# A state-space stage whose TensorE reads the entering states straight from the two state arrays, by row halves, instead of from copies

## The chip, the cores and the metric

The kernel runs on one core of one Trainium2 chip. The metric is device time of one execution in microseconds (us); lower is better. The median of three runs of the kernel before is 2295.76 us (2292.45 to 2296.31).

## The reference, cut to what matters

The program is a two-layer encoder: one layer of dilated attention, one bidirectional diagonal state-space layer, and a final norm, on 1024 prompt and 256 sample tokens. Only the state-space layer is touched. Of it, this is what the changed stage computes:

```python
def _ssm_direction(u, a_re, a_im, log_step, b_re, b_im, c_re, c_im):
    """One forward-in-position S5 scan. u: (B, S, G, Cg) float32; a: (G, P); log_step: (G,);
    b: (G, P, Cg); c: (G, Cg, P). Returns Re(C h): (B, S, G, Cg)."""
...
    def step(carry, uc):
        h0r, h0i = carry
        bu_re = jnp.einsum('btgc,gpc->btgp', uc, bb_re)
        bu_im = jnp.einsum('btgc,gpc->btgp', uc, bb_im)
        _, _, hr, hi = lax.associative_scan(_complex_affine_combine, (ar_full, ai_full, bu_re, bu_im), axis=1)
        hr = hr + pw_re * h0r[:, None] - pw_im * h0i[:, None]
        hi = hi + pw_re * h0i[:, None] + pw_im * h0r[:, None]
        y = jnp.einsum('btgp,gcp->btgc', hr, c_re) - jnp.einsum('btgp,gcp->btgc', hi, c_im)
        return (hr[:, -1], hi[:, -1]), y
...
def _ssm_mixer(hn, w_in, a_re, a_im, log_step, b_re, b_im, c_re, c_im, d, w_glu, b_glu, w_out):
...
    y = (y_fwd + y_bwd).reshape(bsz, s, SSM_WIDTH) + d.astype(f32) * uf
    gl = jax.nn.gelu(y)
    y = gl * jax.nn.sigmoid(gl @ w_glu.astype(f32) + b_glu.astype(f32))
```

There are 64 groups of 16 channels with 64 states in each direction. `y_fwd` comes from a scan forward in position, `y_bwd` from the same scan over the flipped sequence, flipped back.

## The kernel before

The program runs five stages one after another: attention, the combination of its three groups, the output projection with the norm, the state-space stage (`ssm_stage`) and the closing stage (gate, output product, final norm). A barrier stands between two stages.

`ssm_stage` cuts the 1280 tokens into 160 chunks of 8 (`NC = 160`: 128 of the prompt, 32 of the sample). Chunks are taken in pairs, so there are 80 pairs (`PAIRS_ALL`, 64 of the prompt). Rows 0 to 63 of every state tile hold the forward states, rows 64 to 127 the backward ones. In its first half TensorE projects the tokens (L158 to L160, three products for each pair of split operands), gets from each chunk the state that leaves it (L1936), and builds the kernels of a chunk (`kernels`). VectorE scans over the pairs of chunks. Two arrays then hold, for each group, the state that enters each chunk: `states_first` (`first[rows, g, ri]`, 80 values in a row) for one chunk of each pair and `states_ends` (`ends[rows, :, g, ri]`, 80 values that stand 128 elements apart) for the other. The backward rows stand in reversed order.

The late half, which the change is about, goes through the 64 groups in their order. VectorE's `complete(q)` finishes the states of four groups at a time (a quarter, `QG = 4`; four operations at L1485, L1486, L1490, L1492 by `carry_over`) and counts `whole`. Then the entering states of these four groups are copied into one of two buffers `en`, in the order of the chunks: the forward rows by GpSimd (two copies, L1851 and L1852), the backward rows by ScalarE (`entering`, four copies at L1764; for the first quarter VectorE does it, L1914). The buffers are called `front_entering_first` and `front_entering` in the profile.

TensorE does three products for each group, all over the full 128 rows and all 160 chunks, and sums them in one bank of `front_states_ps`:

```python
                o = ps[:, g % 4, 0:NC]
                pe.matmul(o, late_m[b % SETS][:, j], late_u[b % SETS][:, j], start=True, stop=False)
...
                for ri in range(2):
                    last = pe.matmul(o, late_operand(b, ri, j), en[(g // QG) % 2][:, g % QG, ri],
                                     start=False, stop=(ri == 1))
```

The first (L1985) is the chunk's own part, the other two (L1994) the real and imaginary parts of the entering state. All are float32, and the profile shows each float32 product as two loads of the stationary operand and two MATMUL records. ScalarE turns the sum into `front_y` by a GELU (L1821); eight groups make a block, which is stored by ScalarE's queue (L1824) or by SP (`y_store`, L1675). SP also loads the operands of a block four blocks ahead (`late_load`). Between the groups ScalarE rounds two weight tiles (`g_split`) and two finished blocks (`v_split`, L1781, ahead of groups 55 and 61).

The order is written out by hand on each engine; counting semaphores tie the engines: `whole` (VectorE), `en_fwd` and `en_bwd` (GpSimd and ScalarE), `y_done` (TensorE's three products of a group), `y_out` (ScalarE's GELU, which frees one of four banks).

## Time and profile before

| what | value |
|---|---|
| median of three runs | 2295.76 us |
| the profiled execution, its own time | 2295.14 us |
| its span in the trace | 2293.3 us |
| TensorE, busy over the span | 2195.4 us (96%), 13834 MATMUL records |
| VectorE, ScalarE, GpSimd busy | 1113.3, 813.9, 900.0 us |
| start of the late half on TensorE (first L1985) | 1975.24 us |
| end of its last GELU | 2052.14 us |
| first product of the closing stage | 2056.41 us |

The profile is one execution on the hardware. A row of the timeline gives start and length of merged neighbouring instructions of one kind; MATMUL records overlap, so what a product costs is read from the distance of the starts, not from a record's length. PEld is TensorE's load of the stationary operand. "128\*64" is the size of the stationary operand: rows by columns. The granted clock is the share of TensorE's upper level (2.4 GHz).

### The profile page before, as it was taken

The numbers are of one execution on the slowest core, as the hardware profiler recorded it, in microseconds if no ns is written. First come the engines' busy times: TensorE is split into PE (matmuls) and PEld (weight loads), VectorE is DVE, ScalarE is ACT, GpSimd is POOL, SyncE is SP. The second block draws the span as 40 slices with busy tenths as digits, with TensorE's granted clock in tenths as the row PEclk, the third lists the DMA queues.
The fourth block names the chain that finished last, engine by engine and source line by source line (L and its number), as shares of the span: only waits on it lengthen the run. The fifth ranks groups of instructions, "written<-read, shape, count | busy, mean of one in ns | idle before, by whom it ended". The sixth has DMA issues, their size and how long they took to land. (4 is left out here: it accounts for less than half of the span.)

```text
span 2293.3 us, 36242 instructions
## 1 busy us (share of the span) xinstructions
PE 2195.4 (96%) x13834; PEld 1833.3 (80%) x13834; DVE 1113.3 (49%) x2486; ACT 813.9 (35%) x2092; POOL 900.0 (39%) x1326
## 2 busy tenths in 40 slices
PE   7899999999999999999999997987999999979998
PEld 7688888888888888888888886775888887868886
DVE  6333333334444444443343333435537789986633
ACT  5233333333333333333333334223223332564221
POOL 5666666666666666662211110323001112441200
PEclk9899999999999999999999999998999999989999
DMA  5122222222222222223222214886435568875443
GB/s 190 51 74 86 86 81 80 81 81 80 84 84 85 85 86 85 86 86 102 79 63 79 67 53 141 285 289 232 137 102 165 172 181 227 316 224 193 160 150 110
DMA packets 146428, 292.34 MB, mean 127 GB/s; under 512 B 32976, under 2 KB 86864, under 8 KB 143184
## 3 DMA queue, kind: packets, MB, share of 16 engines
q1 hardware_dynamic: 145824, 288.06, 39.6%
q8 instruction: 110, 1.80, 0.3%
q10 hardware_dynamic: 432, 1.97, 0.2%
q14 instruction: 62, 0.51, 0.1%
HBM read 173.74 MB, written 84.77 MB: 113 GB/s over the span
## 5 line engine op out<-in xcount | busy, mean ns | idle before, releaser
L923 PE MATMUL pj<-hT_hi,w_hi 128*128 128x512 f32 (+1 forms) x1704 | 608.3, 357 | 2.2
L923 PE MATMUL pj<-hT_hi,w_lo 128*128 128x512 f32 (+1 forms) x1704 | 607.3, 356 | 0.0
L923 PE MATMUL pj<-hT_lo,w_hi 128*128 128x512 f32 (+1 forms) x1704 | 606.2, 356 | 0.0
L595 POOL TENSOR_TENSOR att_sw<-att_sw,att_rope 128x1280 f32<-128x1280 f32 x47 | 198.5, 4223 | 542.3 <-DMA att_sw<-att_t 542.2
L923 PEld LDWEIGHTS pj<-hT_hi,w_hi 128*128 128x128 f32 x1704 | 322.3, 189 | 51.0 <-issue 4.7
L923 PEld LDWEIGHTS pj<-hT_lo,w_hi 128*128 128x128 f32 x1704 | 322.4, 189 | 44.3
L923 PEld LDWEIGHTS pj<-hT_hi,w_lo 128*128 128x128 f32 x1704 | 322.2, 189 | 43.1
L640 ACT ACTIVATE att_pr<-att_pr,att_stats 128x128 f32<-128x128 f32 (+2 forms) x480 | 213.1, 448 | 273.5 <-DVE att_stats L769 273.5
L678 ACT COPY att_t<-pj 128x512 f32<-128x512 f32 (+1 forms) x210 | 105.0, 507 | 292.3 <-PE pj L923 285.0
L567 POOL TENSOR_TENSOR att_prod<-att_power,att_ab 128x128 f32<-128x128 f32 x416 | 162.4, 422 | 8.4
L795 DVE TENSOR_TENSOR att_t<-att_t,att_rope 128x1280 f32<-128x1280 f32 x48 | 71.6, 1493 | 192.7 <-DMA att_sw<-att_t 185.0
L742 DVE TENSOR_TENSOR w_lo<-w_raw,w_hi 128x1024 fp32r<-128x1024 f32 x71 | 91.8, 1293 | 136.2 <-ACT w_hi L608 136.2
L660 ACT COPY att_o<-att_po 128x256 f32<-128x256 f32 x120 | 64.2, 535 | 255.8 <-PE att_po L889 255.5
L787 DVE COPY att_pt<-att_tr 128x256 f32<-128x256 f32 (+1 forms) x96 | 35.8, 414 | 244.7 <-PE att_tr L875 244.5
L807 DVE TENSOR_TENSOR att_qk<-att_t,att_sw 128x256 f32<-128x256 f32 (+1 forms) x79 | 104.3, 1355 | 83.8 <-POOL att_sw L595 73.4
L769 DVE CUSTOM_DVE_ANT_0 att_pr<-att_sc,att_mask 128x128 f32<-128x128 f32 (+2 forms) x480 | 141.5, 350 | 0.8 <-PE att_sc L863 0.8
L158 PE MATMUL front_pj<-hidden_hi,gate_hi 128*128 128x512 f32 (+1 forms) x384 | 141.0, 367 | 0.4 <-PEq L142 0.4
L781 DVE COPY att_pt<-att_tr 128x512 f32<-128x512 f32 (+1 forms) x72 | 62.6, 869 | 157.7 <-PE att_tr L875 157.3
L159 PE MATMUL front_pj<-hidden_lo,gate_hi 128*128 128x512 f32 (+1 forms) x384 | 137.3, 358 | 0.0
L160 PE MATMUL front_pj<-hidden_hi,gate_lo 128*128 128x512 f32 (+1 forms) x384 | 137.3, 357 | 0.0
L889 PE MATMUL att_po<-att_pt,att_val 128*64 128x128 f32 (+1 forms) x1536 | 122.3, 285 | 0.8 <-DVE att_pt L781 0.8
L863 PE MATMUL att_sc<-att_qk 64*128 64x128 f32 (+2 forms) x960 | 111.7, 351 | 10.2 <-DVE att_qk L807 10.2
(314 smaller groups left out, 4086.2 us busy)
## 6 DMA issues: line engine op xcount, KB each, us to landing
w_raw<-in_w_att_dram SPq DMA_DIRECT2D x72, 512.0 KB, 3.6
att_sw<-att_t SPq DMA_DIRECT2D x188, 160.0 KB, 3.8
o_scratch<-att_o SPq DMA_DIRECT2D x24, 640.0 KB, 5.5
comb_o<-o_scratch SPq DMA_DIRECT2D x24, 640.0 KB, 6.8
placed_f<-att_place SPq DMA_DIRECT2D x8, 1024.0 KB, 4.5
e_scratch<-att_place SPq DMA_DIRECT2D x8, 1024.0 KB, 4.5
comb_fpre<-placed_f SPq DMA_DIRECT2D x16, 512.0 KB, 6.0
f_scratch<-comb_ft SPq DMA_DIRECT2D x16, 512.0 KB, 3.7
```

Of the source, the lines that this page charges most:

```text
L158: pe.matmul(out, lh, rh, start=first, stop=False)
L159: pe.matmul(out, lh, rl, start=False, stop=False)
L160: return pe.matmul(out, ll, rh, start=False, stop=last)
L567: pool.tensor_tensor(prod[:, j], old[:, x], y, ALU.mult).then_inc(pool_step, 1)
L595: pool.tensor_tensor(turn_half(n), turn_half(n), rope[:, 1], ALU.mult).then_inc(sin_done, 1)
L640: act.activation(pr[:, b, h, 0:w], pr[:, b, h, 0:w], ACT.Exp, bias=st[:, g % 2, i, head, 0:1], scale=-1.0, accum_out=st[:, g % 2, i, head, ...
L678: act.copy(dst, src).then_inc(chunk_out, 1)
L769: dve.tensor_tensor_reduce(pr[:, b, h, 0:w], sc[:, h, 256 * b:256 * b + w], mask[:, a:a + w], -SCALE, 3e38, ALU.add, ALU.min, st[:, g % 2, ...
L807: last = dve.tensor_tensor(out, a, b, ALU.add)
L863: last = pe.matmul(sc[:, h, 256 * b:256 * b + w], qk[rows, unit % 2, Q_TILE, i * P:(i + 1) * P], qk[rows, unit % 2, K_TILE, k0:k0 + w], st ...
L889: last = pe.matmul(po[cols, b * P:(b + 1) * P], val[0:k, unit % 2, blk, cols], pt[0:k, b, h, q * P:(q + 1) * P], start=(q == 0), stop=(q = ...
L923: last = pe.matmul(pj[:, c % 3, 0:n], w[:, which, kt], h[:, kt, lo:lo + n], start=(r == 0), stop=(r == CHUNK_MMS - 1))
```

## The change

The copies into `en` are gone, with both buffers, GpSimd's part of the late half and VectorE's copies for the first quarter. TensorE reads `states_ends` and `states_first` themselves. For each part (real, imaginary) and each array (`h`, the chunk's place in its pair) it does one product of rows 0 to 63 into the group's bank `o`, every second column, and one of rows 64 to 127 into another bank `r` (one of the projection's four banks `front_pj`). The backward result in `r` is still in reversed order: ScalarE copies it into `back` with the columns turned (`turn_back`, two copies, prompt and sample), and TensorE adds it to `o` by a product with a unit matrix (`join`), two groups later (`BACK_AHEAD = 2`). SP loads the unit matrix at the stage's start.

```diff
+        back = m.sb("backward", [P, SETS, NC])
+        ident = m.sb("ident", [P, P])
...
             sp.dma_start(dec[:], decay_scratch).then_inc(dec_in, 16)
+            sp.dma_start(ident[:], ident_d).then_inc(ident_in, 16)
...
-        def entering(act, q):
-
-            g = slice(QG * q, QG * q + QG)
-            act.wait_ge(whole, 4 * (q + 1))
-            if q >= 2:
-                act.wait_ge(y_done, QG * (q - 1))
-            for dst, src in backward(q):
-                act.copy(dst, src).then_inc(en_bwd, 1)
...
+            def turn_back(g):
+                act.wait_ge(back_done, g + 1)
+                if g >= SETS:
+                    act.wait_ge(y_done, g - SETS + 1)
+                for lo, hi in ((0, PC), (PC, NC)):
+                    act.copy(back[:, g % SETS, lo:hi], pj[:, g % 4, lo:hi][:, ::-1]).then_inc(back_out, 1)
...
-                if g % QG == 0 and g // QG + 1 < HALVES:
-                    entering(act, g // QG + 1)
+                if g == 0:
+                    for ahead in range(BACK_AHEAD):
+                        turn_back(ahead)
+                if g + BACK_AHEAD < SG:
+                    turn_back(g + BACK_AHEAD)
                 act.wait_ge(y_done, g + 1)
...
-            for q in range(HALVES):
-                if q == 1:
-                    pool.wait_ge(done, 3 * NT - MIXED)
-                if q >= 2:
-                    pool.wait_ge(y_done, QG * (q - 1))
-                pool.wait_ge(whole, 4 * (q + 1))
-                g = slice(QG * q, QG * q + QG)
-                dst = en[q % 2][0:64].rearrange("p g r (j h) -> p h g r j", h=2)
-                pool.tensor_copy(dst[:, 0], ends[0:64, :, g].rearrange("p c g r -> p g r c")).then_inc(en_fwd, 1)
-                pool.tensor_copy(dst[:, 1], first[0:64, g]).then_inc(en_fwd, 1)
...
+            def join(g):
+                pe.wait_ge(back_out, 2 * (g + 1))
+                pe.matmul(ps[:, g % 4, 0:NC], ident[:], back[:, g % SETS], start=False, stop=True).then_inc(y_done, 1)
+
...
+                if g == 0:
+                    pe.wait_ge(ident_in, 16)
+                    pe.wait_ge(out, 3 * NT)
+                    pe.wait_ge(step, 4 * (PAIRS_P - 2) + 2)
                 if g % QG == 0:
-                    q = g // QG
-                    pe.wait_ge(en_fwd, 2 * (q + 1))
-                    if q == 0:
-                        pe.wait_ge(en_first, 4)
-                    else:
-                        pe.wait_ge(en_bwd, 4 * q)
+                    pe.wait_ge(whole, 4 * (g // QG + 1))
+                if g >= 4:
+                    pe.wait_ge(back_out, 2 * (g - 3))
+                r = pj[:, g % 4, 0:NC]
                 for ri in range(2):
-                    last = pe.matmul(o, late_operand(b, ri, j), en[(g // QG) % 2][:, g % QG, ri],
-                                     start=False, stop=(ri == 1))
-                last.then_inc(y_done, 1)
+                    e = late_operand(b, ri, j)
+                    for h in range(2):
+                        for rows, dst in ((slice(0, 64), o), (slice(64, P), r)):
+                            src = first[rows, g, ri] if h else ends[rows, :, g, ri]
+                            last = pe.matmul(dst[:, h::2], e[rows], src, start=(dst is r and (ri, h) == (0, 0)), stop=(dst is r and (ri, h) == (1, 1)))
+                last.then_inc(back_done, 1)
+                if g >= BACK_AHEAD:
+                    join(g - BACK_AHEAD)
+            for g in range(SG - BACK_AHEAD, SG):
+                join(g)
```

On TensorE, in the middle of the late half, two groups stood like this before (`front_m` is the chunk's own operand, `front_e` that of the entering states):

```order
L1985 MATMUL front_states_ps<-front_u_late_18393,front_m_18394 128x160
L1994 MATMUL front_states_ps<-front_entering_first,front_e_18392 128x160 x2
L1985 MATMUL front_states_ps<-front_u_late_18393,front_m_18394 128x160
L1994 MATMUL front_states_ps<-front_entering_first,front_e_18392 128x160 x2
L1985 MATMUL front_states_ps<-front_u_late_18393,front_m_18394 128x160
L1994 MATMUL front_states_ps<-front_entering,front_e_18392 128x160 x2
```

One group of the changed kernel, with the unit product (L1958) of the group two before it behind its own products:

```order
L1969 MATMUL front_states_ps<-front_u_late_18393,front_m_18394 128x160
L1984 MATMUL front_states_ps<-states_ends,front_e_18392 128x80
L1984 MATMUL front_pj<-states_ends,front_e_18392 128x80
L1984 MATMUL front_states_ps<-states_first,front_e_18392 128x80
L1984 MATMUL front_pj<-states_first,front_e_18392 128x80
L1984 MATMUL front_states_ps<-states_ends,front_e_18392 128x80
L1984 MATMUL front_pj<-states_ends,front_e_18392 128x80
L1984 MATMUL front_states_ps<-states_first,front_e_18392 128x80
L1984 MATMUL front_pj<-states_first,front_e_18392 128x80
L1958 MATMUL front_states_ps<-front_backward,front_ident 128x160
```

Three products a group have become ten; eight of them take half the rows and half the columns, in pairs of neighbours with different rows and different banks, and two take all 128 rows.

On ScalarE, at the start of the late half, before (each L1764 is a copy into the entering buffers of four groups):

```order
L1821 ACT_TABLE_LOAD
L1821 ACTIVATE front_y<-front_states_ps 128x160 x4
L1764 COPY front_entering_first<-states_first 64x8x64
L1764 COPY front_entering_first<-states_ends 64x8x64
L1764 COPY front_entering_first<-states_first 64x8x16
L1764 COPY front_entering_first<-states_ends 64x8x16
```

and in the changed kernel (L1773 is `turn_back`, L1815 the GELU):

```order
L1773 COPY front_backward<-front_pj 128x32
L1815 ACT_TABLE_LOAD
L1815 ACTIVATE front_y<-front_states_ps 128x160
L1773 COPY front_backward<-front_pj 128x128
L1773 COPY front_backward<-front_pj 128x32
L1815 ACTIVATE front_y<-front_states_ps 128x160
```

Four copies for four groups have become two for each group, out of a bank that TensorE has just filled.

## Rows read from the trace of the kernel before

**Rows 1.** Windows of the late half: busy time by engine, granted clock, DMA share, GB/s.
```profile
1975.24:2052.14 76.90, 61.00 (x386) 57.19 (x384) 74.67 (x51) 56.48 (x130) 51.67 (x30) 0.93 0.87 288
2005.00:2010.00 5.00, 3.18 (x22) 2.73 (x21) 4.93 (x5) 3.50 (x9) 3.34 (x3) 1.00 1.03 419
2010.00:2015.00 5.00, 3.23 (x16) 2.74 (x16) 4.95 (x4) 2.50 (x8) 3.46 (x2) 0.85 1.02 417
```

**Rows 2.** Timeline of TensorE in the late half: start, length, line, operation, count.
```profile
2033.27 0.43 PE L1985 MATMUL front_states_ps<-front_u_late,front_m 128*128 128x160 f32 x2
2033.54 0.71 PE L1994 MATMUL front_states_ps<-front_entering_first,front_e 128*128 128x160 f32 x4
2034.08 0.43 PE L1985 MATMUL front_states_ps<-front_u_late,front_m 128*128 128x160 f32 x2
...
2014.74 0.74 PE L1985 MATMUL front_states_ps<-front_ub,front_m 128*128 128x160 f32 x2
...
2016.34 0.72 PE L1985 MATMUL front_states_ps<-front_ub,front_m 128*128 128x160 f32 x2
```

**Rows 3.** Waits from 1975.24 to 2056.5: who for whom, total, times, longest.
```profile
PE front_states_ps L1985 <- ACT front_y L1821: 9.6, 6, 5.3
...
PE front_states_ps L1994 <- POOL front_entering L1852: 2.4, 3, 1.0
```

**Rows 4.** Timelines of VectorE, 1960.5 to 1974.4 and 2003.5 to 2016.
```profile
1964.91 1.31 DVE L1485 TENSOR_TENSOR front_pair_tmp<-states_ends,front_decay 128x640 f32<-128x640 f32 x1
...
1969.07 1.30 DVE L1485 TENSOR_TENSOR front_pair_tmp<-states_ends,front_decay 128x640 f32<-128x640 f32 x1
...
2003.87 1.29 DVE L1485 TENSOR_TENSOR front_pair_tmp<-states_ends,front_decay 128x640 f32<-128x640 f32 x1
...
2009.45 1.30 DVE L1485 TENSOR_TENSOR front_pair_tmp<-states_ends,front_decay 128x640 f32<-128x640 f32 x1
```

**Rows 5.** Timelines of TensorE (PE, PEld) in the attention stage, in narrow windows about 1002.
```profile
1001.77 0.28 PE L889 MATMUL att_po<-att_pt,att_val 128*64 128x128 f32 x2
...
1001.98 0.19 PEld L863 LDWEIGHTS att_sc<-att_qk 64*128 64x128 f32 x2 [0.17 <-issue]
...
1002.08 0.30 PEld L863 LDWEIGHTS att_sc<-att_qk 64*128 64x128 f32 x4
...
1001.98 0.71 PE L863 MATMUL att_sc<-att_qk 64*128 64x128 f32 x8
...
1002.41 0.28 PE L863 MATMUL att_sc<-att_qk 64*128 64x128 f32 x2
1002.62 0.33 PE L875 MATMUL att_tr<-att_ident,att_pr 128*128 128x128 f32 x1
```

**Rows 6.** Groups by line, PEld, 1600 to 1980: count, busy, mean ns, idle before.
```profile
L159 PEld LDWEIGHTS front_pj<-hidden_lo,gate_hi 128*128 128x128 f32 x384 | 72.4, 189 | 10.8
...
L158 PEld LDWEIGHTS front_pj<-hidden_hi,gate_hi 128*128 128x128 f32 x384 | 72.3, 188 | 14.6 <-issue 2.3 <-ACT front_ot L1800 1.5
```

**Rows 7.** Groups by line and form, ScalarE, two windows: count, busy, mean ns, idle before.
```profile
L1764 ACT COPY front_entering<-states_ends 64x512 f32<-64x512 f32 x8 | 8.7, 1090 | 0.0
...
L1764 ACT COPY front_entering<-states_first 64x512 f32<-64x512 f32 x8 | 5.4, 669 | 4.8 <-DVE states_first L1492 3.8 <-PE front_states_ps L1994 1.0
...
L1743 ACT COPY states_first<-front_states_ps 64x160 f32<-64x160 f32 x64 | 18.7, 292 | 2.8 <-PE front_states_ps L1936 0.6
```

**Rows 8.** Timeline of ScalarE: copies from PSUM, and about the late half's start and end.
```profile
1946.26 0.27 ACT L1806 COPY front_ub<-front_states_ps 128x128 f32<-128x128 f32 x1 [0.43 <-PE front_states_ps L1956]
1946.42 0.26 ACT L1807 COPY front_ub<-front_states_ps 128x112 f32<-128x112 f32 x1
...
1975.44 0.38 ACT L1800 ACTIVATE front_ot<-front_pj 128x256 f32<-128x256 f32 x1 [2.22 <-PE front_pj L160]
...
2048.04 2.56 ACT L1781 CAST hidden_hi<-front_ub 128x1280 fp32r<-128x1280 f32 x1
...
2051.83 0.30 ACT L1821 ACTIVATE front_y<-front_states_ps 128x160 f32<-128x160 f32 x1 [0.69 <-PE front_states_ps L1994]
```

More of the change, by code:

```diff
@@ L1513, in stored_by, with ssm_stage @@
         return sum(16 if i < len(self.v) else 16 * L for i in range(b % 2, b + 1, 2))
-def ssm_stage(nc, w_d, g_d, base, hh, hl, skip_d, f_scratch, e_scratch, bb_scratch, c0_scratch, decay_scratch,
+def ssm_stage(nc, w_d, g_d, base, hh, hl, ident_d, skip_d, f_scratch, e_scratch, bb_scratch, c0_scratch, decay_scratch,
               u_scratch, z_scratch, toeplitz, y_scratch, first, ends, shared, pj, hand):
@@ L1525, in ssm_stage @@
     KERNEL_TILE = NB + 1
+    BACK_AHEAD = 2
     HALVES = SG // QG
@@ L1544, in ssm_stage @@
         e2, u2, m2 = placed("e2", [P, 2, GB, P])[:], placed("u_late2", [P, GB, NC])[:], placed("m2", [P, GB, P])[:]
-        e5, en_late = placed("e5", [P, 2, GB, P])[:], placed("entering", [P, QG, 2, NC])[:]
+        e5 = placed("e5", [P, 2, GB, P])[:]
         assert at <= base + 4 * KT * TOK
@@ L1556, in ssm_stage @@
         m0 = m.sb("m0", [P, GB, P])[:]
-        en = (m.sb("entering_first", [P, QG, 2, NC])[:], en_late)
+        back = m.sb("backward", [P, SETS, NC])
+        ident = m.sb("ident", [P, P])
         step_dec = m.sb("step_decay", [P, 2, SG, 2])
@@ L1587, in ssm_stage @@
         late_in = [m.sem(f"late_in{b}") for b in range(SETS)]
-        en_fwd, en_bwd, en_first, y_done, y_out, whole = (
-            m.sem(n) for n in ("en_fwd", "en_bwd", "en_first", "y_done", "y_out", "whole"))
+        ident_in, back_done, back_out, y_done, y_out, whole = (
+            m.sem(n) for n in ("ident_in", "back_done", "back_out", "y_done", "y_out", "whole"))
         block = ctx.enter_context(m.block())
@@ L1745, in evict @@
                    .then_inc(fwd, 1)
-        def backward(q):
-            g, rows = slice(QG * q, QG * q + QG), slice(64, P)
-            dst = en[q % 2][rows].rearrange("p g r (j h) -> p h g r j", h=2)
-            out = []
-            for lo, hi in ((0, PAIRS_P), (PAIRS_P, PAIRS_ALL)):
-                out.append((dst[:, 0, :, :, lo:hi], first[rows, g, :, lo:hi][:, :, :, ::-1]))
-                out.append((dst[:, 1, :, :, lo:hi], ends[rows, lo:hi, g][:, ::-1].rearrange("p c g r -> p g r c")))
-            return out
-        def entering(act, q):
-            g = slice(QG * q, QG * q + QG)
-            act.wait_ge(whole, 4 * (q + 1))
-            if q >= 2:
-                act.wait_ge(y_done, QG * (q - 1))
-            for dst, src in backward(q):
-                act.copy(dst, src).then_inc(en_bwd, 1)
         @block.scalar
@@ L1910, in _ @@
                 complete(q)
-                if q == 0:
-                    dve.wait_ge(whole, 4)
-                    for dst, src in backward(0):
-                        dve.tensor_copy(dst, src).then_inc(en_first, 1)
             for n in range(2):
@@ L1985, in _ @@
                 pe.matmul(o, late_m[b % SETS][:, j], late_u[b % SETS][:, j], start=True, stop=False)
+                if g == 0:
+                    pe.wait_ge(ident_in, 16)
+                    pe.wait_ge(out, 3 * NT)
+                    pe.wait_ge(step, 4 * (PAIRS_P - 2) + 2)
                 if g % QG == 0:
-                    q = g // QG
-                    pe.wait_ge(en_fwd, 2 * (q + 1))
-                    if q == 0:
-                        pe.wait_ge(en_first, 4)
-                    else:
-                        pe.wait_ge(en_bwd, 4 * q)
-                for ri in range(2):
-                    last = pe.matmul(o, late_operand(b, ri, j), en[(g // QG) % 2][:, g % QG, ri],
-                                     start=False, stop=(ri == 1))
-                last.then_inc(y_done, 1)
+                    pe.wait_ge(whole, 4 * (g // QG + 1))
+                if g >= 4:
+                    pe.wait_ge(back_out, 2 * (g - 3))
+                r = pj[:, g % 4, 0:NC]
+                for ri in range(2):
+                    e = late_operand(b, ri, j)
[8 more added lines that the diff above has]
+                join(g)
 def close_stage(nc, w_d, bias_d, base, shared, hand, y_scratch, z_scratch, mid, w2_d, res, gain, dest, d_stored):
@@ L2351, in build @@
                     ends = scan.enter_context(nc.sbuf_tensor("states_ends", [P, PAIRS_ALL, SG, 2], F32))
-                    ssm_stage(nc, a["w_ssm"], a["w_glu"], base, hh, hl, a["skip"], f_scratch, e_scratch, bb_scratch, c0_scratch,
+                    ssm_stage(nc, a["w_ssm"], a["w_glu"], base, hh, hl, a["ident"], a["skip"], f_scratch, e_scratch, bb_scratch, c0_scratch,
                               decay_scratch, u_scratch, z_scratch, toeplitz, ys_scratch, first, ends, shared, pj, hand)
```

## The prediction

> **What bounds the kernel now.** I read first the windows over the late half, because the page's 40 slices mix stages. The late half takes 76.90 us from TensorE's first L1985 to the end of the last GELU, with TensorE's records covering 61.00 us of it and VectorE's 74.67 us [rows 1]. The timeline of TensorE then gives the price of a group where nothing is late: two groups start at 2033.27 and 2034.08, so 0.815 us for six passes (each float32 product is two), or 0.136 us for a pass over 160 columns; 64 groups are 52.2 us [rows 2]. So 76.9 - 52.2 = 24.7 us of the late half are waits and slow passes. The waits name them: TensorE stood 9.6 us for ScalarE's GELU, which came late behind its four copies or behind a store, and 2.4 us for GpSimd's copies into one of the two buffers [rows 3]; and where it had stood, the clock fell, and a group took 1.60 us (2014.74 to 2016.34) instead of 0.815 [rows 2]. VectorE is the pace behind the copies: four groups' states take it 4.16 us while GpSimd is idle (1964.91 to 1969.07) and 5.58 us while GpSimd copies (2003.87 to 2009.45), against 3.26 us of TensorE's work on the same four groups [rows 4].
>
> So there is something to win, at most those 24.7 us: with the copies gone, VectorE runs at 4.16 us a quarter and nothing of GpSimd stands between it and TensorE. What the change pays for it is more passes on TensorE, and that is what decides.
>
> **The change, part by part.** Removed: GpSimd's 32 copies, ScalarE's 60, VectorE's 4. VectorE's last quarter is then finished by 1964.91 + 14 x 4.16 = 2023 us, even without the time of its own four copies. TensorE will need its quarters later than that, as the sum shows; so no group waits for `whole` any more.
>
> *TensorE's own passes.* The chunk's own product stays: 2 passes, 0.27 us. The unit product adds 2 passes over 160 columns, another 0.27 us. The two products with the entering state (4 passes, 0.54 us) become eight products of 64 rows and 80 columns, 16 passes. The nearest rows are the attention scores, also float32, 64 rows by 128, with the two halves of the rows taking turns [rows 5]. There eight passes run in pairs, one of each half: loads start two at a time at 1001.98 and 1002.08, and from the first pair's start (1002.08, with the second loads) to the last pair's (1002.41) there are three steps, 0.11 us each. So the halves do run side by side, and 16 passes are 8 steps. But a step will not shrink with the columns. The first loads take from 1001.98 to 1002.08, 0.10 us, with nothing else running, and in the late half each load again brings 128 columns. The second product on the same operand does not spare its load: L158 and L159 share the stationary operand and show 384 loads each, 188 and 189 ns a record [rows 6]. So a step is the longer of load (0.11 us) and stream (80 columns, half of 0.136: 0.068 us), and I take 0.11 us. Bounds: 0.068 us if loads were quite hidden, 0.22 us if the halves did not pair.
>
> *Changing between 128 and 64 rows.* The same rows show what the turn to other tile sizes costs [rows 5]. L889's last pass starts at 1001.77 and the first scores stream at 1002.08: 0.31 us where a step is 0.11. Going back, the last scores start at 1002.41 and L875's load only at 1002.62, 0.21 us later, with the load of 0.10 us (fewer columns there) still to come. The loads that are otherwise pulled ahead wait until the array is empty (0.17 us of PEld idle). So each change costs 0.20 us. Before, the late half had none; now every group has two: 0.40 us, or 25.6 us over 64 groups, more than all that could be won. Bounds: 0 and 0.20 us each.
>
> *The strided read.* Four of the eight steps read `states_ends`, whose elements stand 512 bytes apart. No row shows TensorE doing that. ScalarE, reading the same array so, takes 1090 ns for 512 elements against 669 ns from `states_first`: 0.82 ns an element more [rows 7]. Lower bound for TensorE: nothing. Upper: the same 0.82 ns, 0.066 us for 80 columns, which makes the stream 0.134 us, longer than the load. I take the upper end, as it is the only row on this array. The Trainium skill ("SBUF — State Buffer", Door 1, the box on cachelines) speaks the same way against this read: full bandwidth needs at least two accesses within a 16-byte line, and here every column has a line of its own. By that rule the sum below is the one with 0.134; if TensorE's port were exempt, the one with 0.11.
>
> *Sum for a group.* Four passes of 160 columns 0.544, two changes 0.40, four strided steps 4 x 0.134 = 0.536, three others 3 x 0.11 = 0.33, and the last step's stream 0.068 (nothing to load behind it): **1.88 us**, against 0.815. Without the strided price it is 1.78 us. 64 groups: 120.2 us (114.0).
>
> *Start and end.* The first half products need the projection's banks, so they wait for the last SiLU, until 1975.82 [rows 8], some 0.25 us. At the end the last group's result goes to ScalarE's two copies (0.27 us each) and back to the unit product before the GELU; two other unit products cover most of it, and 0.5 us stay. ScalarE's cast of 2.56 us ahead of group 61 stands before the copies of group 63 and delays them by about 1.1 us; the one ahead of group 55 has two groups' time to hide. Together 1.9 us.
>
> *ScalarE otherwise.* For each group it has two copies and a GELU, 0.27 + 0.27 + 0.30 = 0.84 us [rows 8], all under TensorE's 1.88 us; each has at least one whole group of slack, since the unit product comes two groups later and a bank is used again after four. I cost these 128 copies at nothing; if TensorE's group fell under 0.84 us ScalarE would set the pace. The GELU's late spells vanish for the same reason, also the one behind a block's store, since a block now takes 15 us instead of 9.6. SP's one more load (the unit matrix) goes out before the stage's weights of tile 2, which are needed two tiles later: nothing. Operand loads of a block start three blocks ahead, in time before and all the more now. The barrier, SP's last eight stores and the closing stage are moved, not changed.
>
> *Total.* The late half becomes 120.2 + 1.9 = 122.1 us, 45.2 us more than 76.9. The profiled execution took 2295.14 us, 0.6 us under the median of 2295.76, so the forecast is 2295.14 + 45.2 = **2340 us**; with the plain read it is 114.0 + 1.9 - 76.9 = 39.0 us more, 2334 us.
>
> **The rivals.** *Faster: overlap is complete.* If the loads hid wholly behind the streams of the other half and changing the row count cost nothing, a group would be 0.544 + 8 x 0.068 = 1.09 us, the late half 71.6 us and the time 2290 us. Every wait for copies is gone in this case, which is the change's point. It decides from a group under (76.9 - 1.9) / 64 = 1.17 us. Against it stand both the 0.31 us gaps and the 0.11 us steps in rows 5. Chance 0.04.
>
> *Cheap changes.* The steps are as I say, but the drain is hidden: 0.544 + 0.536 + 4 x 0.11 = 1.52 us a group, 99.2 us, 2317 us. For it: in the attention stage the changes lie at waits on other engines, which may lengthen them. Against it: the gap is the same, 0.20 us, on the way in and on the way back [rows 5]. Chance 0.08.
>
> *Strided output.* The half products write every second column of a bank. ScalarE reads every second element of PSUM at no visible price (292 ns for 160 elements [rows 7] against 0.30 us for a GELU of 160 in a row [rows 8]), but no row shows TensorE writing so. If it doubled all eight streams to 0.136 us, a group would be 2.03 us and the time 2350 us; on top of the strided read, some 2.3 us and 2366 us. The Trainium skill ("PSUM — Partial Sum Buffer", Specifications) says that any pattern that is not contiguous slows matmuls significantly; that would be this rival, and no row here decides it. Chance 0.14.
>
> *Half clock.* In the late half the clock fell to its lower level (1.2 GHz) after stretches where TensorE stood: 1.00 at 3.18 us busy of 5 with 22 passes, 0.85 in the next 5 us with 16 [rows 1]. Now TensorE never waits long, and streams some 70% of a group. If the half rows and gaps still let it fall for the whole half, a group would be nearly twice as long, 3.7 us, and the time about 2455 us. Chance 0.04.
>
> *It does not do what it says:* the waits stay in another form, since ScalarE's copies of a bank or the GELU come late. That needs a group under 0.84 us of TensorE's work, which none of these has; it is contained in the others.
>
> **How the numbers follow.** The forecast, with the strided read paid or not (2340 or 2334), has 0.70: 0.42 and 0.28. Together with the strided output at 2350, the range 2325 to 2354 holds eight in ten; below it lie the cheap changes and the full overlap, above it the dearer output and the half clock. A measurement of this kernel tells 0.2% (4.6 us) from no change. Only the full overlap is faster by that; between it and 2300 us almost nothing leads: faster 0.04, same 0.03, slower 0.93.
>
> **What would show it.** In the changed profile: L1969's starts 1.8 to 1.9 us apart through the whole late half, with no long TensorE wait; L1984's steps 0.11 us on `states_first` and 0.13 on `states_ends`; a gap of 0.2 us in PEld ahead of the first L1984 and of L1958 in each group; VectorE done with its quarters at about 2020 us, while TensorE goes on until about 2097 us; clock 1.00. A group under 1.2 us, or long waits of TensorE on ScalarE, would make it wrong.

## The result and the profile after

The changed kernel is slower: 2343.56 us (median of 4 executions, 2341.77 to 2346.28) against 2294.11 us before (4 executions, 2291.02 to 2296.31), a ratio of 1.0215 with a 95% interval of 1.0201 to 1.0229. The forecast was 2340 us with a range of 2325 to 2354.

The profiled execution took 2341.77 us, 46.6 us more than the profiled one of before. The windows of the late half, from TensorE's first L1969 to the end of the last GELU, show where (busy time of PE, PEld, VectorE, ScalarE, GpSimd, then granted clock, DMA share and GB/s):

```profile
2020.00:2050.00 30.00, 30.00 (x322) 25.95 (x323) 2.45 (x2) 12.57 (x52) 0.00 (x0) 1.00 0.62 197
...
1975.68:2096.90 121.22, 119.81 (x1282) 103.12 (x1280) 48.79 (x47) 49.73 (x198) 0.00 (x0) 1.00 0.57 183
```

The late half is 121.22 us long against 76.90 [rows 1]: 44.3 us more. TensorE's records, 61.00 us of it before, now fill 119.81, at full clock throughout; GpSimd does nothing in it. What TensorE does in one group is in its timeline:

```profile
2012.73 0.43 PE L1969 MATMUL front_states_ps<-front_u_late,front_m 128*128 128x160 f32 x2
2013.10 0.38 PE L1984 MATMUL front_states_ps<-states_ends,front_e 64*128 64x80 f32 x1
2013.11 0.38 PE L1984 MATMUL front_pj<-states_ends,front_e 64*128 64x80 f32 x1
2013.31 0.31 PE L1984 MATMUL front_states_ps<-states_ends,front_e 64*128 64x80 f32 x1
...
2013.45 0.24 PE L1984 MATMUL front_states_ps<-states_first,front_e 64*128 64x80 f32 x1
...
2013.53 0.27 PE L1984 MATMUL front_states_ps<-states_first,front_e 64*128 64x80 f32 x1
...
2013.64 0.32 PE L1984 MATMUL front_states_ps<-states_ends,front_e 64*128 64x80 f32 x1
...
2013.79 0.31 PE L1984 MATMUL front_states_ps<-states_ends,front_e 64*128 64x80 f32 x1
...
2013.93 0.24 PE L1984 MATMUL front_states_ps<-states_first,front_e 64*128 64x80 f32 x1
...
2014.02 0.27 PE L1984 MATMUL front_states_ps<-states_first,front_e 64*128 64x80 f32 x1
...
2014.22 0.54 PE L1958 MATMUL front_states_ps<-front_backward,front_ident 128*128 128x160 f32 x2
2014.60 0.43 PE L1969 MATMUL front_states_ps<-front_u_late,front_m 128*128 128x160 f32 x2
```

A line of `front_states_ps` has its twin on `front_pj` at most 0.01 us later (shown once): the halves run side by side, in eight steps. From one group to the next are 1.87 us in these two rows; over 63 groups, from 1975.68 to 2092.90, they are 1.86 on the average. Before it was 0.815 [rows 2]. The weight loads of the same group (PEld):

```profile
2013.45 0.20 PEld L1984 LDWEIGHTS front_states_ps<-states_first,front_e 64*128 64x128 f32 x1
...
2013.94 0.20 PEld L1984 LDWEIGHTS front_pj<-states_first,front_e 64*128 64x128 f32 x1
2014.22 0.30 PEld L1958 LDWEIGHTS front_states_ps<-front_backward,front_ident 128*128 128x128 f32 x2
```

The waits of the late half (who for whom, total, times, longest) have little in them that holds TensorE:

```profile
ACT front_backward L1773 <- PE front_pj L1984: 64.7, 60, 1.3
DVE hidden_lo L1900 <- ACT hidden_hi L1765: 55.5, 2, 46.9
...
PEld front_states_ps L1984 <- issue: 11.1, 63, 0.5
...
PE front_states_ps L1958 <- ACT front_backward L1773: 0.8, 1, 0.8
```

Now the others wait for TensorE: ScalarE 60 times for the half products. TensorE itself stands for another engine once, for 0.8 us, at the last group behind ScalarE's cast. The 63 waits of PEld, 0.18 us on the average, are the change to 64 rows, one in each group. The 9.6 us and 2.4 us of [rows 3] are gone, and VectorE runs as it does alone: its L1486 takes 1261 ns a piece (groups by line of VectorE), and its last quarter ends at 2018.30 + 0.82 = 2019.1 us, 78 us before the late half's end.

```profile
L1486 DVE TENSOR_TENSOR front_pair_tmp<-states_ends,front_decay 128x640 f32<-128x640 f32 x11 | 13.9, 1261 | 0.0
```

Of the 46.6 us, 44.3 are the late half. It also started 0.4 us later, and from its end to the program's end are 243.0 us against 241.2. In the profiles below, whose code outside the late half is the same, the start lies between 1970.8 and 1977.1 us and that rest between 238.2 and 243.0; I count these 2.3 us as scatter and compare late halves.

### The profile page after: what moved, and what is told of

The parts are those of the page before. It is cut to its first block and busy times, and to the rows that moved or that the text cites. A ratio compares the mean times of both kernels' runs of the same rounds, so it can differ in the third digit from the quotient of the medians.

```text
span 2339.9 us, 38099 instructions
## 1 busy us (share of the span) xinstructions
PE 2254.7 (96%) x14730; PEld 1879.6 (80%) x14730; DVE 1087.3 (46%) x2482; ACT 806.1 (34%) x2160; POOL 843.1 (36%) x1294
## 5 line engine op out<-in xcount | busy, mean ns | idle before, releaser
L923 PEld LDWEIGHTS pj<-hT_lo,w_hi 128*128 128x128 f32 x1704 | 322.3, 189 | 44.3
```

The costliest lines, as they stand in the source:

```text
L923: last = pe.matmul(pj[:, c % 3, 0:n], w[:, which, kt], h[:, kt, lo:lo + n], start=(r == 0), stop=(r == CHUNK_MMS - 1))
```

## The experiments

One theory and three rivals are at stake. The theory: TensorE's own work sets the time, and a group is four passes of 160 columns, two changes of row count at 0.20 us, and eight steps of which four pay for a strided read (a step is the distance from one pass of a half to its next). The rivals: the changes of row count cost nothing and the steps are simply long; the strided output is what costs; the steps follow the streamed columns. A second set of kernels asks of the kernel before what its copies had cost.

| kernel | median us | ratio to before (95%) | late half us | one group us |
|---|---|---|---|---|
| the change | 2343.56 | 1.0215 (1.0201 to 1.0229) | 121.22 | 1.86 |
| batch_two | 2334.89 | 1.0185 (1.0170 to 1.0200) | 114.93 | 3.49 for two |
| plain_read | 2334.92 | 1.0187 (1.0170 to 1.0204) | 116.79 | 1.79 |
| plain_output | 2341.30 | 1.0210 (1.0195 to 1.0225) | 121.23 | 1.86 |
| halves_in_turn | 2345.18 | 1.0225 (1.0210 to 1.0240) | 125.04 | 1.93 |
| full_rows | 2316.64 | 1.0100 (1.0087 to 1.0114) | 96.26 | 1.43 |
| no_copies | 2287.78 | 0.9968 (0.9958 to 0.9979) | 72.50 | 0.82 |
| no_copies_stores | 2280.59 | 0.9948 (0.9932 to 0.9964) | 68.02 | 0.82 |
| stores_first | 2292.80 | 0.9997 (0.9988 to 1.0006) | 75.79 | |
| scalar_forward | 2294.37 | 0.9999 (0.9990 to 1.0008) | 77.53 | |
| scalar_and_stores | 2287.82 | 0.9978 (0.9970 to 0.9987) | 71.69 | |
| scalar_thirds | 2288.63 | 0.9984 (0.9975 to 0.9993) | 73.74 | |

Late halves and groups are of the profiled execution, a group from one own product's start to the next. short_stream, which has two times, follows in the text. The ratios of batch_two and plain_read lie at the edge of the change's interval; what tells the split kernels apart is the group in the profile, which repeats from group to group.

### The change of row count: batch_two and full_rows

batch_two works on two groups at a time; the sums then need five banks and the backward part three.

```diff
-            for g in range(SG):
+            def own(g):
...
+            def halves(g):
...
+            for g in range(0, SG, 2):
+                own(g)
+                own(g + 1)
+                halves(g)
+                halves(g + 1)
                 if g >= BACK_AHEAD:
-                    join(g - BACK_AHEAD)
+                    join(g - 2)
+                    join(g - 1)
```

> TensorE takes two groups at a time: both groups' own products, then both groups' half products, then two unit products, so the row count changes twice for two groups instead of twice for each. Theory (each change costs 0.20 us): 0.20 us less for a group on the average, a pair of groups in about 3.3 us instead of 3.73, the late half about 12.8 us shorter, the time about 2331 us. Rival (the changes cost nothing and the group is long for its passes alone): no difference within 2 us, pairs of groups 3.7 us apart.

Measured: 3.49 us for two groups instead of 3.73, the late half 6.3 us shorter. The direction is the theory's, the size only half. The timelines (TensorE, weight loads in a narrow window, ScalarE) account for the rest:

```profile
2013.16 0.82 PE L1971 MATMUL front_states_ps<-front_u_late,front_m 128*128 128x160 f32 x4
2013.91 0.38 PE L1989 MATMUL front_states_ps<-states_ends,front_e 64*128 64x80 f32 x1
```
```profile
2013.44 0.19 PEld L1971 LDWEIGHTS front_states_ps<-front_u_late,front_m 128*128 128x128 f32 x1
```
```profile
2013.09 0.30 ACT L1818 ACTIVATE front_y<-front_states_ps 128x160 f32<-128x160 f32 x1 [1.07 <-PE front_states_ps L1961]
```

By the code the second own product may load only when the GELU of its bank ends, at 2013.09 + 0.30 = 2013.39. Its load comes at 2013.44, ahead of a stream that would have started at 2013.43, so the load lies open. Without that wait four passes take 0.54 us (4 x 0.136) plus the turn to 64 rows; from 2013.16 to 2013.91 are 0.75 us. The turn takes 0.23 - 0.14 = 0.09 us here as in the change (2012.73 + 0.14 to 2013.10), so 0.12 us are this wait. Where the second group's steps follow the first's, the last stream also grows from 0.07 to a step of 0.11. So one turn there and back, which a pair of groups saves, costs 0.24 + 0.12 + 0.04 = 0.40 us.

full_rows asks the same in another way: the same eight steps without any change of row count (the edit is shown against plain_read, below).

```diff
-                    for h in range(2):
-                        for rows, dst in ((slice(0, 64), o), (slice(64, P), r)):
-                            src = first[rows, g, ri]
-                            last = pe.matmul(dst[:, h::2], e[rows], src, ...)
+                    for h in range(2):
+                        last = pe.matmul((r if ri else o)[:, h::2], e, first[:, g, ri], ...)
```

> Beside plain_read: the eight products of 64 rows become four of 128 rows and 80 columns on states_first, so TensorE has the same eight steps behind one another and never changes the row count; forward and backward parts are no longer kept apart, so the late half's output is not the reference's. Theory (each change costs 0.20 us): four passes of 160 columns 0.54 and eight steps of 0.11, 1.42 us a group against 1.79 in plain_read, the time about 2311 us. Rival (the change of row count costs nothing, the steps of halves are simply long): 1.79 us a group, about 2335 us.

```profile
2013.02 0.43 PE L1969 MATMUL front_states_ps<-front_u_late,front_m 128*128 128x160 f32 x2
2013.29 0.57 PE L1982 MATMUL front_states_ps<-states_first,front_e 128*128 128x80 f32 x4
2013.69 0.61 PE L1982 MATMUL front_pj<-states_first,front_e 128*128 128x80 f32 x4
2014.14 0.48 PE L1958 MATMUL front_states_ps<-front_backward,front_ident 128*128 128x160 f32 x2
2014.45 0.43 PE L1969 MATMUL front_states_ps<-front_u_late,front_m 128*128 128x160 f32 x2
```

A group takes 1.43 us (2013.02 to 2014.45), plain_read's 1.79: 0.36 us for two changes, 0.18 each, or 0.40 us if the last step's 0.04 us is counted as in batch_two, since here too another load stands behind the last stream. The first half step stands 0.27 us after the own product (two passes), with nothing between. The rival that changes are free falls. The time came out at 2316.64 instead of 2311. About half of the difference is the late half, which has 96.26 us and not 64 x 1.43 + 2 = 93.5: TensorE now waited 2.3 us for ScalarE, 1.3 of it at the end. The rest is no more than the scatter named above.

### The strided read, the strided output and the step: plain_read, plain_output, short_stream

```diff
-                            src = first[rows, g, ri] if h else ends[rows, :, g, ri]
+                            src = first[rows, g, ri]
```

> All sixteen half passes read states_first, also where states_ends belongs, so the part of the output that comes from the state at the chunks' ends is not computed; the number of products and their sizes stay. Theory (the strided read makes four of eight steps longer by 0.024 us or more): a group 0.10 to 0.13 us shorter, 1.74 to 1.77 us, the late half 6 to 8 us shorter, about 2336 us. Rival (the load of the weights sets every step and the read is hidden): no difference, 1.86 us a group.

The timeline of TensorE, one line of the two halves:

```profile
2012.16 0.43 PE L1969 MATMUL front_states_ps<-front_u_late,front_m 128*128 128x160 f32 x2
...
2012.70 0.27 PE L1984 MATMUL front_states_ps<-states_first,front_e 64*128 64x80 f32 x1
...
2012.81 0.27 PE L1984 MATMUL front_states_ps<-states_first,front_e 64*128 64x80 f32 x1
...
2012.92 0.27 PE L1984 MATMUL front_states_ps<-states_first,front_e 64*128 64x80 f32 x1
...
2013.95 0.43 PE L1969 MATMUL front_states_ps<-front_u_late,front_m 128*128 128x160 f32 x2
```

Behind the first, which has the change of row count in it, all steps are 0.11 us now, the group 1.79 us. The strided read costs 0.07 us a group, 4.4 us in the late half (121.22 - 116.79), less than the 0.10 to 0.13 expected. The rows of the change show where the difference lies: a strided stream is longer than I took it (0.14 and 0.15 us from 2013.31, 2013.64 and 2013.79), but the first step on `states_first` behind it shrinks to 0.08 or 0.09 us (2013.45 to 2013.53, 2013.93 to 2014.02). Why it shrinks is open: the load of that step's weights stands on record at 2013.45, beside the stream and not under the strided one. The Trainium skill's rule on 16-byte lines ("SBUF — State Buffer", Door 1) holds in its direction here: a stream of 80 columns, 0.07 us by half of the 0.136 (an estimate), takes 0.14 where each column has its line. No run here varied the stride.

```diff
-                            last = pe.matmul(dst[:, h::2], e[rows], src, ...)
+                            last = pe.matmul(dst[:, 80 * h:80 * h + 80], e[rows], src, ...)
```

> The half products write 80 neighbouring columns of the bank instead of every second one, so the chunks' columns come out in another order and the output is not in the order of the reference; everything else stays. Theory (writing every second column costs nothing): no difference, 1.86 us a group, within 2 us of the changed kernel. Rival (the strided output lengthens the streams): the group falls by 0.1 us or more, the time by 6 us or more.

Measured: 121.23 us for the late half against 121.22. Writing every second column of a bank costs nothing here. The Trainium skill ("PSUM — Partial Sum Buffer", Specifications) says that any pattern that is not contiguous slows matmuls significantly; for products of 80 float32 columns the late half shows no such thing, and the measurement decides. A stream longer by up to 0.04 us would stay hidden under the load; the rival's doubling to 0.136 us would not, as the steps on `states_first` would grow by 0.03 us.

```diff
-                            last = pe.matmul(dst[:, h::2], e[rows], src, ...)
+                            last = pe.matmul(dst[:, h:80:2], e[rows], src[:, 0:40], ...)
```

short_stream has this edit on plain_read.

> plain_read with half of the columns: each half product reads and writes 40 columns instead of 80, so half of the late half's state part is left out beside what plain_read leaves out. Theory (a step of 0.11 us is the load of 128 columns of weights, the stream of 80 columns is hidden under it): the steps stay 0.11 us, a group loses only the last step's 0.03 us, 1.74 to 1.79 us, the time within 3 us of plain_read. Rival (the step follows the columns that it streams): eight steps some 0.04 us shorter, 1.45 to 1.50 us a group, about 2316 us.

```profile
1981.00 0.28 PE L1984 MATMUL front_states_ps<-states_first,front_f 64*128 64x40 f32 x1
...
1981.11 0.28 PE L1984 MATMUL front_states_ps<-states_first,front_f 64*128 64x40 f32 x1
```

The step is 0.11 us with 40 columns as with 80 (2012.70 to 2012.81 in plain_read), so it is not the stream. Nor is it a fixed time of a pass: in the first half of the stage, before the change, products whose stationary operand has 16 columns run much closer.

```profile
1901.17 0.28 PE L1949 MATMUL front_states_ps<-front_ub 128*16 128x16 f32 x16
1901.39 0.27 PE L1954 MATMUL front_states_ps<-front_f,front_ub 64*16 64x112 f32 x1
```

Sixteen passes, which the code sends to four places of the bank in turn, start within 0.22 us there (1901.17 to 1901.39). Even if the four places ran side by side, that is four passes of each in 0.22 us, 0.055 us a pass. What is left for the 0.11 us is the load of 128 columns of weights. The Trainium skill ("TensorE: Matmul & The Clock Gate", LDWEIGHTS) gives a load in ns as its columns divided by 1.2, whatever the rows: 107 ns for 128, as an estimate from that formula. The trace agrees, with 0.11 us at 64 rows (plain_read) and 0.10 to 0.11 at 128 (full_rows).

The time held a surprise. Two executions took 2333.4 and 2333.7 us, within 2 us of plain_read as expected, and two 2423.6 and 2425.8; the profile is of one of these. Its windows:

```profile
1977.10:1982.00 4.90, 4.65 (x57) 0.98 0.91 318
1982.00:2180.91 198.91, 198.57 (x1226) 0.50 0.33 104
```

(busy time of TensorE, granted clock, DMA share, GB/s). The clock fell to its lower level (1.2 GHz) in the third group and stayed there to the end of the late half, which took 203.8 us, with TensorE busy by its records throughout and waiting for no other engine. Ahead of the fall it had done what plain_read does, with half of the columns in each step; plain_read kept 1.00. No run shows why two of the four executions fell and two did not.

### The order of the halves: halves_in_turn

```diff
-                    for h in range(2):
-                        for rows, dst in ((slice(0, 64), o), (slice(64, P), r)):
+                    for rows, dst in ((slice(0, 64), o), (slice(64, P), r)):
+                        for h in range(2):
```

> The half products on rows 0 to 63 (both state arrays) come before those on rows 64 to 127, instead of taking turns; the result is the same. Theory (the two row halves run side by side only when their products stand next to each other): 16 steps in place of 8 for a part of the group, up to 8 x 0.11 = 0.9 us more a group, up to 56 us more in all; half of that, if products of the two halves still meet where the order turns. Rival (the passes of the two halves never ran side by side, and a step is 0.05 us of each): no difference.

```profile
2012.93 0.43 PE L1969 MATMUL front_states_ps<-front_u_late,front_m 128*128 128x160 f32 x2
2013.30 0.38 PE L1984 MATMUL front_states_ps<-states_ends,front_e 64*128 64x80 f32 x1
2013.31 0.38 PE L1984 MATMUL front_pj<-states_ends,front_e 64*128 64x80 f32 x1
2013.51 0.31 PE L1984 MATMUL front_states_ps<-states_ends,front_e 64*128 64x80 f32 x1
```

The times can't be told apart (1.0225 and 1.0215, the intervals overlap), as the rival has it; but the mechanisms of both, my theory and the rival, fall. The program now gives four passes into `front_states_ps` ahead of the first into `front_pj`, and still that one starts at 2013.31, before the second of the four at 2013.51. The halves run side by side without standing side by side in the program; a group lost only 0.06 us on the average (3.8 us of the late half over 64 groups).

### What the copies had cost: no_copies, no_copies_stores

no_copies is the kernel before without any copy of entering states:

```diff
-                    last = pe.matmul(o, late_operand(b, ri, j), en[(g // QG) % 2][:, g % QG, ri],
+                    last = pe.matmul(o, late_operand(b, ri, j), first[:, g].rearrange("p r n -> p (r n)"),
```

> The kernel before with every copy into the entering state left out; TensorE reads states_first, real and imaginary part in a row as 160 columns, in its place, so the late half's output is not the reference's. This is the most that could be won by removing copies at no price. Theory (24.7 us of waits and slow passes come from the copies and from VectorE slowed by GpSimd): 0.815 us a group where nothing is late, late half 53 to 58 us, 19 to 24 us less than before, about 2272 us; VectorE's quarters 4.16 us each. Rival (VectorE would be late even alone, 14 quarters of 4.16 us from 1964.91 on, and sets the end at 2023 + its splits): 5 to 10 us less, about 2286 us.

```profile
1974.24:2046.74 72.50, 56.43 (x386) 54.74 (x384) 47.86 (x47) 26.12 (x70) 0.00 (x0) 0.91 0.92 306
2020.00:2035.00 15.00, 8.59 (x45) 8.59 (x45) 0.00 (x0) 2.78 (x11) 0.00 (x0) 0.61 0.78 177
```
```profile
2026.06 0.89 ACT L1819 ACTIVATE front_y<-front_states_ps 128x160 f32<-128x160 f32 x4 [14.81 <-DMA ys_scratch<-front_y]
```

The theory's parts came true and its result did not. VectorE, alone, does a quarter in 4.0 to 4.1 us and is done at 2017.6 us; a group is 0.82 us. But the late half lost only 4.4 us (the time 6.9). ScalarE stood 14.8 us for the store of a block, which held TensorE for 12.2 us; the granted clock is 0.61 on the mean of the window from 2020 to 2035 us, in which TensorE stands until 2026.4. The rival's time was near (2286), but its reason, VectorE, was wrong. So I put SyncE's store ahead of its load, as in stores_first below:

> no_copies with SyncE's store of a finished block ahead of its load for the closing stage (the same output is left out as in no_copies). Theory (in no_copies the time that the copies gave back went into one stall of 13.2 us, where ScalarE waits for the store of a block, and into the low clock behind it): the stall goes, the late half takes 56 to 60 us, 12 to 16 us less than no_copies, about 2274 us. Rival (the DMA engines are full in this stage, so the wait only moves to another transfer): within 4 us of no_copies, about 2286 us.

```profile
2000.00:2020.00 20.00, 10.92 (x76) 10.65 (x76) 16.61 (x17) 3.63 (x13) 0.00 (x0) 0.84 1.05 376
```
```profile
2001.42 9.87 SPq L1675 DMA_DIRECT2D ys_scratch<-front_y  x8
2011.34 6.41 SPq L1682 DMA_DIRECT2D front_ot<-ys_scratch  x8
```
```profile
2018.80 0.89 ACT L1819 ACTIVATE front_y<-front_states_ps 128x160 f32<-128x160 f32 x4 [11.22 <-DMA ys_scratch<-front_y]
```

It lies between the two: a late half of 68.02 us, 4.5 less than no_copies, and the wait for the store is still 11.2 us. The DMA engines are full by the profile (share 1.05) from 2000 to 2020 us, and SyncE's eight store issues alone take 9.87 us there. So with copies that cost nothing at all, and in the better of two orders of the transfers, 8.9 us of the late half (76.90 - 68.02) were had, not the 24.7 that the prediction named as the most. What TensorE stood for was a store behind full DMA engines; that their whole traffic and not its order sets this is argued, as a third order was not run.

### Two edits that gain on the kernel before

```diff
+                if b >= len(hand.v):
+                    sp.wait_ge(y_out, GB * (b + 1))
+                    y_store(b)
                 if b >= SETS - 1 and b - SETS + 1 < len(hand.v):
                     v_load(b - SETS + 1)
-                if b >= len(hand.v):
-                    sp.wait_ge(y_out, GB * (b + 1))
-                    y_store(b)
```

> The kernel before with SyncE's store of a finished block put ahead of its load for the closing stage; the result is the same. Theory (VectorE slowed by GpSimd paces the late half, TensorE's stall of 5.6 us behind ScalarE's store wait of 4.6 us is caught up later): 0 to 1 us less. Rival (that stall lies on the path that sets the end): 4 to 6 us less, about 2289 us.

Measured: no difference (0.9988 to 1.0006), as the theory has it. ScalarE's longest wait for a store fell from 4.6 to 0.7 us, while VectorE stayed busy for 73.58 of the 75.79 us; that it still sets the end is argued from this.

```diff
             for dst, src in backward(q):
                 act.copy(dst, src).then_inc(en_bwd, 1)
+            dst = en[q % 2][0:64].rearrange("p g r (j h) -> p h g r j", h=2)
+            act.copy(dst[:, 1], first[0:64, g]).then_inc(en_bwd, 1)
...
-                pool.tensor_copy(dst[:, 1], first[0:64, g]).then_inc(en_fwd, 1)
+                if q == 0:
+                    pool.tensor_copy(dst[:, 1], first[0:64, g]).then_inc(en_fwd, 1)
```

> The kernel before with GpSimd's second copy of each quarter (the forward half of states_first, 1.6 to 1.7 us) moved to ScalarE, where it should take some 0.75 us; the result is the same. Theory (GpSimd beside VectorE stretches VectorE's quarters, and the last quarter's copies on GpSimd stand between VectorE and TensorE): VectorE's quarters about 0.3 us shorter, 14 of them 4 us, and 1 us less behind the last: 4 to 5 us less, about 2289 us. Rival (ScalarE has no room, its copies make the GELUs late): no gain, or some us slower.

No gain (0.9990 to 1.0008), though VectorE's quarters fell to about 5.1 us and its last one ended at 2033.3 us instead of 2042.8. The gain went into TensorE's waits for the GELU, 16.5 us in all where [rows 3] had 9.6, one of them 6.5 us behind the store. Then both edits together:

> scalar_forward and stores_first together on the kernel before; the result is the same. Theory (alone, each only moved the bound to the other: VectorE's pace in the one, a stall of 7.45 us behind a store in the other): 4 to 8 us less than before, about 2288 us. Rival (ScalarE's copies make the GELUs late and the clock low, whatever the stores do): within 2 us of before.

2287.82 us, 0.9978 (0.9970 to 0.9987): 0.2% faster than before, and 2.3% than the change. ScalarE's wait for the store is 2.6 us where scalar_forward had 6.2, TensorE's longest wait for a GELU 2.9 where it was 6.5 (13.0 in all remain), and VectorE is done at 2034.4 us. Its windows, and GpSimd and VectorE in its timelines:

```profile
1973.33:2045.02 71.69, 57.83 (x386) 54.14 (x384) 66.66 (x51) 65.15 (x145) 27.42 (x15) 0.98 0.90 309
```
```profile
2006.94 1.33 POOL L1853 COPY front_entering<-states_ends 64x640 f32<-64x640 f32 x1 [3.77 <-PE front_states_ps L1997]
```
```profile
2006.24 0.86 DVE L1490 TENSOR_TENSOR states_first<-states_first,front_pair_tmp 128x640 f32<-128x640 f32 x1
2007.13 1.83 DVE L1492 TENSOR_TENSOR states_first<-states_first,front_pair_tmp 128x640 f32<-128x640 f32 x1
```

One copy of GpSimd, on record from 2006.94 for 1.33 us, makes VectorE's next operation 1.83 us long where it is 0.82 in the change. ScalarE now has 65.15 of 71.69 us. scalar_thirds gives it four more copies (and makes the two casts four groups earlier):

```diff
+    ALL_BY_SCALAR = (4, 7, 10, 13)
...
+            if q in ALL_BY_SCALAR:
+                act.copy(dst[:, 0], ends[0:64, :, g].rearrange("p c g r -> p g r c")).then_inc(en_bwd, 1)
...
+                if q in ALL_BY_SCALAR:
+                    continue
...
-                if g in (55, 61):
+                if g in (51, 57):
```

> scalar_and_stores, and in four of sixteen quarters ScalarE also makes the forward copy of states_ends (some 1.5 us), so that GpSimd stays idle there; ScalarE's two casts come four groups earlier. The result is the same. Theory (VectorE paces: such a quarter takes 4.2 us instead of 5.1): another 3 to 4 us less, about 2284 us. Rival (ScalarE is full): no better than scalar_and_stores, or worse.

VectorE was done at 2029.7 us, 4.7 us earlier than in scalar_and_stores (2034.4), but the time is no better (2288.63): ScalarE is busy 69.81 of 73.74 us, as the rival has it. As the casts moved too, the run does not say which of the two edits took the gain.

## Why the prediction came out

The forecast of 2340 us was 3.6 us under the median, within its range, on the forecast's own mechanism. By its steps:

- *The passes, the pairs and the load.* Four passes of 160 columns at 0.136 us and eight steps set by the load of 0.11 us: shown, by plain_read's 0.11 us steps, by short_stream, where half the columns leave the step as it is, and by the closer passes on 16 columns of weights. That the halves run side by side is shown by the twins 0.01 us apart; they would do so in another order too.
- *Changing the row count.* Taken at 0.20 us each. In the rows of the change the two come to (0.23 - 0.14) + (0.21 - 0.14) = 0.16 us on the way in and (0.20 - 0.07) + (0.38 - 0.27) = 0.24 us on the way back, 0.40 us. The sum is right and its halves are not: it is luck that the one made up for the other. full_rows gives 0.36 to 0.40 and batch_two 0.40 with its wait taken out. The gap in PEld that was to stand ahead of L1958, 0.2 us, is 0.08 (2013.94 + 0.20 to 2014.22), as a part of the way back is the open load behind it. Over 64 groups 0.36 to 0.40 us are 23 to 26 us, more than half of the 44.3. The cheap rival (2317) failed on this. Two readings of [rows 5] were off without moving the 0.20: 1002.08 is the start of the second loads, while the scores' first record starts at 1001.98, and L875's operand has 128 columns, not fewer.
- *The strided read* is the term that was mis-sized: 0.024 us for each of four steps, 0.10 us a group by the sum, against 0.07 measured. The streams are longer than said (0.14, not 0.134) and the step behind them shorter (0.08 to 0.09, not 0.11). The forecast "0.11 us on `states_first`" missed in this form, and as the two errors pull against each other the sum is nearer than its parts.
- *The strided output* (rival, 2350) costs nothing, shown by plain_output.
- *Half clock* (rival, 2455) did not come in the change, where the late half shows 1.00. With half the columns, in short_stream, it came in two of four executions.
- *ScalarE's 128 copies at nothing, no wait for `whole`:* right, TensorE stands 0.8 us in all for another engine. *Start and end 1.9 us:* 121.22 - 64 x 1.86 = 2.2.
- *The total:* the late half was forecast 0.9 us too long (122.1 against 121.22), and the rest of the program, taken as unchanged, came out 2.3 us longer in the profile. That this is scatter is argued from the other profiles.
- *What there was to win:* "at most those 24.7 us" was a bound that held but said too much. With the copies out at no price 8.9 us were had. It did not touch the forecast, as TensorE's passes alone cost more; it might have, had the halves been cheap: the full overlap at 2290 counted on operands and stores that come in time.

## What to carry to other kernels

A product that is split in halves to read data in place pays for its weight loads by the number of passes (here 0.11 us a step, with 40 columns as with 80, with 64 rows as with 128) and for every change of row count (here 0.40 us there and back): count these first, against what the copies really cost. That cost is not the waits in the profile, since the next limit (here a store behind full DMA engines, elsewhere ScalarE) takes most of a removed wait; a kernel that leaves the work out shows it in one run. Two edits that each gain nothing can gain together when each only uncovers the other's wait.

## What the runs showed that I had not expected

- In halves_in_turn products on the two row halves start in the order of their own half: one that the program issues four passes later started at 2013.31 us, beside the first at 2013.30.
- In short_stream TensorE, which waited for no other engine, lost its clock: the profiled execution ran at 0.50 for 198.9 us, one other of four was as long, and two were not. With 80 columns a step the profiles stayed at 1.00. What set the executions apart no run shows.
- A strided stream of 80 float32 columns takes 0.14 to 0.15 us, 0.03 to 0.04 more than the load that sets the other steps, but of that a part is given back in the step behind it (0.08 to 0.09 us): four such steps cost 0.07 us a group.
- GpSimd's one copy of 1.33 us on record made the VectorE operation beside it 1.01 us longer (1.83 against 0.82), three quarters of the copy's own time.
